# One PSUM bank more for the first chunks of a projection, three reordered vector steps, and a shared last scaling, in a two-layer hybrid decoder on eight cores

## The chip, the cores and the metric

The kernel runs on the eight cores of one Trainium2 chip. Every core computes one of the eight batch rows by itself; no core waits for another. The metric is the device time of the slowest core, in microseconds (us).

## What is computed

The reference is a trunk of two decoder layers over x of 8 x 4096 x 1024 in float32. Cut to what matters:

```python
for i in range(2):
    hn = rms_norm(h, norm_mix[i])
    # layer 0: causal means over 2/4/8/16 tokens, four groups of 256 channels, then a 256x256 product per group
    # layer 1: attention over a window of 128 keys, 16 query heads, 4 key/value heads, a sink per head, ALiBi bias
    h = h + mix(hn)
    hn = rms_norm(h, norm_ffn[i])
    u = hn @ w_in                       # 1024 -> 2 * 2816
    c = causal_depthwise_conv3(u) + conv_b
    a, g = c[..., :2816], c[..., 2816:]
    h = h + (a * silu(g)) @ w_out       # 2816 -> 1024
return rms_norm(h, norm_f)
```

## The kernel before

**Tiles and windows.** A core works in tiles of 512 tokens, with channels on the 128 partitions, so that h of a tile is eight chunks of 128 x 512 float32. There are NT = 8 tiles per layer and NF = 16 windows f: f = 0 to 7 are the feed-forward parts of layer 0, f = 8 to 15 those of layer 1. Each window runs the in-projection of its tile, the out-projection, and between them the token mixer of the next tile m = f + 1: pooling where m < 8 (`pool_window`, f = 0 to 6), attention where m >= 8 (`attention_window`, f = 7 to 14). Window 15 has no next tile. Three buffers `hb` hold h; h passes through DRAM between the layers. Weights are cast to bf16 once, kept in DRAM, and loaded by SyncE in pieces of up to 1 MB into four slots, in the order that the list `order` gives.

**Order.** Each engine runs its own program, written out by hand (`tensor_program`, `scalar_program`, `vector_program`, `gpsimd_program`, `sync_program`). Within an engine everything runs in the order written; engines are tied by semaphores. `v_t0` counts VectorE's finished convolution taps, `v_y` its additions of the out-projection into h, `v_v` the value tiles, `g_pn` GpSimd's normalised probabilities, `g_act` its gated products, `a_id` and so on ScalarE's steps.

**In-projection.** Window f has 44 chunks ch of 128 output channels, 8 matmuls each (line 327), written to PSUM bank ch % 6. Two chunks (a and gate) make a pair jj. For a pair, ScalarE applies the middle tap with bias (line 686), VectorE adds the two other taps from PSUM (line 898, four instructions), GpSimd adds the halo of the last tile (`fix`, line 1080), ScalarE takes silu (line 670) and GpSimd multiplies (`gate`, line 1090). From ch = 6, each even chunk waits until the taps of the pair three earlier are done. In windows f > 8 the final norm of tile f - 1 is unfinished when the in-projection begins: its last two matmuls stand behind chunks 1 and 3, and ScalarE computes `rsF` (lines 654 and 656) ahead of the first pair.

**Out-projection.** 8 output chunks d of 22 matmuls (line 368). In pooling windows and in the last window d alternates between banks 6 and 5; `out_first` interleaves the first 18 matmuls of d = 0, the first 18 of d = 1, then the last four of each. Chunk d >= 2 waits for `ffn_add(f, d - 2)` (line 904), VectorE's addition of the bank's old content into h.

**Pooling window.** VectorE's list is `pool_window` of the vector program: `pool_add` j = 0 to 5 (line 877), `ffn_add` 3, `pool_add` 6 and 7, `ffn_add` 4, four `ffn_in` (line 812: hn of the next in-projection, which need `rsN`), `ffn_add` 5, four `ffn_in`, `ffn_add` 6 and 7.

**Attention window.** 16 units u of four heads by 128 queries. In step st: TensorE computes scores of unit st (line 474), transposes unit st - 2 (line 495, after `g_pn`), and multiplies unit st - 3 by the values (line 509); matmuls of q, v and the out-projection are filled in between by `FILL` and `FILL_TO` in fixed numbers. VectorE runs `biased(st)` (line 941), `over(st - 1)` (reciprocal of the sum, line 957, after all four exponentials of st - 1), `maxima(st)` (line 949), then the rest; ScalarE runs `exps(st)` (line 728) after `maxima(st)`; GpSimd runs `over_den` (line 1182) after `over`. `values` (line 972) moves two value tiles at a time from bank 6, after `maxima` of steps 0 and 2. The chunk q5 is the next user of bank 6 and waits for all four value tiles (line 423). FILL puts one of q5's matmuls ahead of the transposes of unit 1.

**The end.** In window 15 ScalarE squares the eight finished chunks of h, TensorE sums them, ScalarE computes `rsF` (its first function needs a table load), VectorE scales all eight chunks (line 812) and ScalarE issues one store of 2 MB (line 632).

Of the kernel before, what the change touches and what calls it, by code (L numbers as in the profile page):

```python
# [46 lines left out]
P_G = 0  # L47
# [21 lines left out]
def build(S):  # L69
    NT = S // T  # L70
# [10 lines left out]
    with ExitStack() as es:  # L81
# [147 lines left out]

        Q_BANK = (2, 3, 7, 7, 7, 6, 7, 6)  # L230
# [15 lines left out]
        def sync_program():  # L246
# [27 lines left out]
            for i in range(NPIECE0, len(order)):  # L274
                kind, f, k = order[i]
                if kind == "in" and f == NT - 1 and k == 6:
                    for n in range(4):
                        if n == 3:
                            sp.wait_ge(pe_pm, 8 * NT)
                        sp.dma_start(out=tab[n][:, :, :], in_=tab_d[:, 1024 * n:1024 * n + 1024]).then_inc(l_tab, 16)  # L280
                off, ncols = COLS[kind, 0 if f < NT else 1, k]
                s = i % NSLOT
                piece_free(i - NSLOT)
                if i - NSLOT < NPIECE0:
                    sp.wait_ge(st_w[s], 16 * ((i - NSLOT) // NSLOT + 1))
                if f == 1:

                    j = i - NPIECE0
                    sp.wait_ge(st_w[j % NSLOT], 16 * (j // NSLOT + 1))
                if f == NT:  # L290
                    sp.wait_ge(l_cast, 16 * NCAST)
                sp.dma_start(out=wslot[s][:, 0:ncols], in_=wbf_d[:, off:off + ncols]).then_inc(l_w[s], 16)
            for i in range(3):
                sp.wait_ge(st_h[i], 16 * len(range(i, NF, 3)))


        def tensor_program():
# [14 lines left out]
            def in_projection(l, f):  # L312
                for j in range(11):
                    s, loaded, got = piece("in", f, j)
                    pe.wait_ge(loaded, got)
                    for sub in range(4):
                        ch = 4 * j + sub
                        k = 22 * f + ch // 2
                        if sub % 2 == 0 and ch >= 6:
                            pe.wait_ge(v_t0, 2 * (k - 3) + 2)  # L320
                        if ch == 4 and f > 0:

                            pe.wait_ge(v_y, 8 * f)
                        for kc in range(KC):
                            if ch == 0:
                                pe.wait_ge(v_hn, 8 * f + kc + 1)
                            mm = pe.matmul(ps[ch % 6][:, :], wslot[s][:, kc * 512 + sub * 128: kc * 512 + sub * 128 + 128],  # L327
                                           hn[:, kc, :], start=(kc == 0), stop=(kc == KC - 1))
                        mm.then_inc(pe_u, 1)
                        if f == 0 and ch in (1, 3, 5):  # L330
                            for c in {1: (0, 1, 2), 3: (3, 4, 5), 5: (6, 7)}[ch]:
                                norm_mm("P", 1, c)
                        if f > NT and ch in (1, 3):
                            norm_mm("F", f - 1, {1: 6, 3: 7}[ch])
# [9 lines left out]
            def out_mms(f, which):  # L344
                for d, kc in which:
                    b = y_bank(f, d)
                    s, loaded, got = piece("out", f, d)
                    if kc == 0:
                        pe.wait_ge(loaded, got)
                        if not attn_window(f):  # L350
                            if d == 0 and f > 0:
                                pe.wait_ge(v_y, 8 * f)
                            if d == 1:
                                pe.wait_ge(v_t0, 44 * f + 42)
# [51 lines left out]
            def q_mms(m, j, lo, hi):  # L406
                t = m - NT
                s, loaded, got = piece("q", m, j // 4)
                if lo == 0:
                    pe.wait_ge(loaded, got)  # L410

                    if j == 0:
                        pe.wait_ge(v_t0, 44 * (m - 1) + 40)
                    elif j == 2:
# [197 lines left out]
        def scalar_program():  # L612
# [10 lines left out]
            def store_h(f):  # L623
# [3 lines left out]
                else:  # L627
                    if f < NF - 1:
                        act.wait_ge(g_fin, 8 * (f - NT) + 8)
                    else:  # L630
                        act.wait_ge(v_fin, 8)
# [40 lines left out]
            def in_projection(l, f):  # L672

                out_at, in_at = (1, 9) if f <= NT else (12, 20)
                for jj in range(FC):
# [7 lines left out]
                    for ag in range(2):  # L683
                        ch = 2 * jj + ag
                        act.wait_ge(pe_u, 44 * f + ch + 1)
                        act.activation(out=TA[k % 4][:, ag, :], in_=ps[ch % 6][:, :], func=AF.Identity,  # L686
                                       bias=pc(cb_col(l, jj, ag)), scale=pc(cw_col(l, 2, jj, ag))).then_inc(a_id, 1)
                        if f % NT < NT - 1:
                            if f % NT > 0 and jj == 0 and ag == 0:
                                act.wait_ge(g_corr, 4 * (f % NT + l * (NT - 1)))  # L690
                            act.copy(ulast[l][:, :, ch], ps[ch % 6][:, 510:512]).then_inc(a_cs, 1)  # L691
# [98 lines left out]
            for f in range(NF):  # L790
# [6 lines left out]
                else:  # L797
                    for d in range(8):
                        act.wait_ge(v_y, 8 * f + d + 1)
                        square("F", f, d, d)  # L800
                    rstd("F", f)
            store_h(NF - 1)
# [6 lines left out]
        def vector_program():  # L809
# [76 lines left out]
            def taps(l, f, jj):  # L886
                k = 22 * f + jj
                for tap, done in ((1, v_t1), (0, v_t0)):
                    sh = 2 - tap
                    for ag in range(2):  # L890
# [7 lines left out]
                        dve.scalar_tensor_tensor(out=TA[k % 4][:, ag, sh:512], in0=ps[ch % 6][:, 0:512 - sh],  # L898
# [8 lines left out]
            def pool_window(f):  # L907
# [8 lines left out]
                for j in range(6):  # L916
                    pool_add(m, j)
                ffn_add(f, 3)
                for j in range(6, 8):
                    pool_add(m, j)  # L920
                ffn_add(f, 4)
                dve.wait_ge(v_hm, 8 * m + 8)
                for c in range(4):
                    ffn_in(m, c)
                ffn_add(f, 5)
                for c in range(4, 8):
# [47 lines left out]
            def attention_window(f):  # L974
# [5 lines left out]
                for st in range(19):  # L980
                    if st < 16:
                        biased(t, st)
                    if 1 <= st < 17:
                        over(t, st - 1)
                    if st < 16:
                        maxima(t, st)
                    if st in (0, 2):
                        values(t, st)
                        values(t, st + 1)
# [37 lines left out]
            for f in range(NF):  # L1027
# [24 lines left out]
                else:  # L1052
# [3 lines left out]
                    for c in range(8):  # L1056
# [3 lines left out]
        def gpsimd_program():  # L1060
# [49 lines left out]
            def final_scale(f, c):  # L1110
                pool.wait_ge(a_fg, 8 * (f - NT) + c + 1)
# [83 lines left out]
            for f in range(NF):  # L1195
# [8 lines left out]
                elif f + 1 < NF:  # L1204
# [3 lines left out]
                    for u in range(16):  # L1208
                        over_den(t, u)
                        if u + 3 < 16:  # L1210
                            sink(t, u + 3)

# [125 lines left out]
```

## Time and profile before

| what | value |
|---|---|
| median of the runs | 2592.15 us (2591.66 to 2592.65, two runs) |
| the profiled execution | 2589.63 us |
| its span, core 6 (slowest of 8) | 2588.6 us |
| spans of the other cores | 2578.5 to 2585.8 us |
| busy on core 6 | TensorE 93%, VectorE 68%, ScalarE 60%, GpSimd 42% |
| granted TensorE clock of core 6, mean | 0.974 |

Times of instructions are counted from the start of the span of core 6. The most windows take 122.6 us with pooling and about 185.5 us with attention. PE is TensorE's matmuls, DVE VectorE, ACT ScalarE, POOL GpSimd. A row's bracket gives how long the engine sat idle before it and which engine ended that.

### The profile page before, as it was taken

The numbers are of one execution on the slowest core, as the hardware profiler recorded it, in microseconds if no ns is written. First come the engines' busy times: TensorE is split into PE (matmuls) and PEld (weight loads), VectorE is DVE, ScalarE is ACT, GpSimd is POOL, SyncE is SP. The second block draws the span as 40 slices with busy tenths as digits, with TensorE's granted clock in tenths as the row PEclk, the third lists the DMA queues.
The fourth block names the chain that finished last, engine by engine and source line by source line (L and its number), as shares of the span: only waits on it lengthen the run. The fifth ranks groups of instructions, "written<-read, shape, count | busy, mean of one in ns | idle before, by whom it ended". The sixth has DMA issues, their size and how long they took to land.

```text
span 2588.6 us, 44317 instructions; the slowest of 8 cores (2578.5 to 2588.6 us)
## 1 busy us (share of the span) xinstructions
PE 2417.7 (93%) x12087; PEld 1074.2 (41%) x12328; DVE 1763.8 (68%) x2658; ACT 1548.0 (60%) x3481; POOL 1088.3 (42%) x1226
## 2 busy tenths in 40 slices
PE   2799999999999999999999999999999999999997
PEld 0334444444444444444444444344444444444443
DVE  5564858677776757758748748758668667577573
ACT  3444655555555555756756856856766767667562
POOL 2341727263544543413416415525434344344251
PEclk7778999999999999999999999999999999999999
DMA  9999968687776857345236245335245344343442
GB/s 228 156 222 234 211 186 218 187 207 211 184 219 172 224 160 260 107 155 201 87 129 212 92 131 196 101 135 204 90 140 188 106 150 172 115 175 106 132 169 100
DMA packets 63600, 431.65 MB, mean 167 GB/s; under 512 B 7168, under 2 KB 7168, under 8 KB 25472
## 3 DMA queue, kind: packets, MB, share of 16 engines
q1 hardware_dynamic: 51120, 327.57, 38.5%
q0 software_dynamic: 6192, 40.41, 11.5%
q10 hardware_dynamic: 6048, 60.82, 6.6%
q8 instruction: 108, 1.77, 0.3%
q14 instruction: 132, 1.08, 0.1%
HBM read 418.31 MB, written 73.40 MB: 190 GB/s over the span
## 4 chain that ended last, share of the span: by engine, by line
PE 68%; ACT 10%; DVE 8%; DMA 7%; issue 5%; POOL 1%; DVEq 0%; ACTq 0%; another core or an unknown queue 0%; SPq 0%; POOLq 0%
PE ps L327 41%; PE ps L368 15%; ACT win L728 8%; DVE nmax L949 5%; PE ps L570 4%; PE ps L310 3%; DMA wslot<-wbf 2%; DMA wslot<-wall 2%; PE ps L423 2%; DMA wbf<-wslot 1%; PE ps L529 1%; POOL win L1182 1%; PE ps L386 1%; ACT ta L686 1%; DVE win L941 1%
## 5 line engine op out<-in xcount | busy, mean ns | idle before, releaser
L327 PE MATMUL ps<-hn,wslot 128*128 128x512 bf16 x5521 | 1241.2, 384 | 40.0 <-DVE ta L898 18.3
L898 DVE SCALAR_TENSOR_TENSOR ta<-ps,par_s,ta 128x511 f32<-128x511 f32 (+1 forms) x1408 | 963.2, 743 | 270.7 <-ACT ulast L691 230.6
L327 PEld LDWEIGHTS ps<-hn,wslot 128*128 128x128 bf16 x5632 | 554.4, 99 | 720.0 <-issue 102.3
L686 ACT ACTIVATE ta<-ps,par_s 128x512 f32<-128x512 f32 x704 | 543.1, 777 | 460.7 <-PE ps L327 448.9
L368 PE MATMUL ps<-actb,wslot 128*128 128x512 bf16 x2739 | 682.9, 384 | 24.7 <-DVE h L904 12.3
L1090 POOL TENSOR_TENSOR actb<-ta 128x512 bf16<-128x512 f32 x352 | 451.6, 1283 | 414.3 <-ACT ta L670 409.2
L368 PEld LDWEIGHTS ps<-actb,wslot 128*128 128x128 bf16 x2816 | 258.8, 98 | 332.0 <-issue 90.3
L1080 POOL TENSOR_TENSOR ta<-ta,corr 128x4 f32<-128x4 f32 x308 | 100.6, 327 | 689.4 <-DVE ta L898 688.3
L1182 POOL TENSOR_TENSOR win<-win,rden 128x1024 bf16<-128x1024 f32 (+1 forms) x128 | 238.9, 1866 | 279.4 <-DVE rden L957 279.4
L638 ACT ACTIVATE sq<-h 128x512 bf16<-128x512 f32 x320 | 189.6, 623 | 230.7 <-PE ps L310 122.5
L728 ACT ACTIVATE win<-win,nmax 128x257 f32<-128x257 f32 (+1 forms) x512 | 252.6, 495 | 82.5 <-DVE nmax L949 82.4
L670 ACT ACTIVATE ta<-ta 128x512 f32<-128x512 f32 x352 | 223.7, 636 | 54.5 <-POOL ta L1080 48.4
L904 DVE TENSOR_TENSOR h<-ps,h 128x512 f32<-128x512 f32 x128 | 87.8, 686 | 150.8 <-PE ps L368 145.9
L1107 POOL TENSOR_TENSOR win<-win 128x527 f32<-128x527 f32 (+3 forms) x146 | 171.2, 1176 | 5.8 <-DVE win L812 5.1
L941 DVE SCALAR_TENSOR_TENSOR win<-ps,tab 128x512 f32<-128x512 f32 (+1 forms) x192 | 121.9, 677 | 72.0 <-PE ps L474 59.5
L949 DVE TENSOR_REDUCE nmax<-win 128x4 f32<-128x1028 f32 (+1 forms) x128 | 154.6, 1207 | 2.7 <-DVE win L941 1.7
L423 PE MATMUL ps<-mx,wslot 128*128 128x512 bf16 x488 | 127.0, 386 | 15.0 <-DVE vv L972 12.7
L310 PE MATMUL ps<-sq,ones_bf 128*128 128x512 bf16 x305 | 109.6, 389 | 28.8 <-ACT sq L638 27.3
L741 ACT COPY win<-ps 128x1024 bf16<-128x1024 bf16 (+1 forms) x128 | 125.6, 981 | 12.1 <-PE ps L495 12.0
L570 PE MATMUL ps<-hn,wslot 128*128 128x512 bf16 x504 | 119.1, 379 | 0.4
L812 DVE SCALAR_TENSOR_TENSOR hn<-h,par_s,rsN 128x512 bf16<-128x512 f32 x128 | 86.7, 747 | 45.4 <-ACT rsN L656 45.4
L997 DVE TENSOR_TENSOR h<-ps,h 128x512 f32<-128x512 f32 x64 | 44.3, 692 | 77.9 <-PE ps L570 77.9
(76 smaller groups left out, 1470.4 us busy)
## 6 DMA issues: line engine op xcount, KB each, us to landing
wslot<-wbf SPq DMA_DIRECT2D x205, 1024.0 KB, 5.7
wslot<-wbf SPq DMA_DIRECT2D x120, 704.0 KB, 4.3
wbf<-wall POOLq DMA_DIRECT2D x21, 1024.0 KB, 16.7
hmid<-h ACTq DMA_DIRECT2D x8, 2048.0 KB, 8.8
h<-hmid ACTq DMA_DIRECT2D x16, 1024.0 KB, 9.7
out<-h ACTq DMA_DIRECT2D x8, 2048.0 KB, 12.2
wslot<-wall POOLq DMA_DIRECT2D x11, 1024.0 KB, 25.2
wbf<-wslot SPq DMA_DIRECT2D x11, 1024.0 KB, 17.6
```

The source lines that it names most:

```text
L310: pe.matmul(ps[norm_bank(kind, f)][:, :], ones_bf[:, :], sqb[(8 * i + c) % 3][:, :], start=(c == 0), stop=(c == 7)).then_inc(pe_nrm, 1)
L327: mm = pe.matmul(ps[ch % 6][:, :], wslot[s][:, kc * 512 + sub * 128: kc * 512 + sub * 128 + 128], hn[:, kc, :], start=(kc == 0), stop=(kc ...
L368: mm = pe.matmul(ps[b][:, :], wslot[s][:, kc * 128:(kc + 1) * 128], actb[:, kc, :], start=(kc == 0), stop=(kc == FC - 1))
L570: mm = pe.matmul(ps[b][:, :], wslot[s][:, kc * 512 + (d % 4) * 128: kc * 512 + (d % 4) * 128 + 128], hn[:, kc, :], start=(kc == 0), stop=( ...
L638: act.activation(out=sqb[k % 3][:, :], in_=hb[f % 3][:, chunk, :], func=AF.Square).then_inc(a_sq, 1)
L670: act.activation(out=TA[k % 4][:, 1, :], in_=TA[k % 4][:, 1, :], func=AF.Silu).then_inc(a_silu, 1)
L686: act.activation(out=TA[k % 4][:, ag, :], in_=ps[ch % 6][:, :], func=AF.Identity, bias=pc(cb_col(l, jj, ag)), scale=pc(cw_col(l, 2, jj, ag ...
L728: act.activation(out=SC[n % 3][:, h, lo:257], in_=SC[n % 3][:, h, lo:257], func=AF.Exp, scale=-1.0, bias=nmax[:, n % 3, h:h + 1], accum_ou ...
L898: dve.scalar_tensor_tensor(out=TA[k % 4][:, ag, sh:512], in0=ps[ch % 6][:, 0:512 - sh], scalar=pc(cw_col(l, tap, jj, ag)), in1=TA[k % 4][: ...
L949: dve.tensor_reduce(out=nmax[:, n % 3, :], in_=SC[n % 3][:, :, keys(t, u):257], axis=mybir.AxisListType.X, op=ALU.min).then_inc(v_mn, 1)
L1090: pool.tensor_tensor(out=actb[:, jj, :], in0=TA[k % 4][:, 0, :], in1=TA[k % 4][:, 1, :], op=ALU.mult).then_inc(g_act, 1)
L1182: pool.tensor_tensor(out=PN[n % 2][:, :, lo:256], in0=SC[n % 3][:, :, lo:256], in1=r, op=ALU.mult).then_inc(g_pn, 1)
```

## The change

1. **Ring.** Chunks 0 to 6 of each in-projection go to banks 0 to 6; later ones to (ch - 1) % 6. Each chunk from 7 on waits for the taps of the pair that had its bank: chunk 7 for pair 0, 9 for 1, 11 for 2, 13 for 3, 14 for 4, and from 14 on as before. Because the last chunks shift by one bank, d = 1 of `out_first` waits for the taps of pair 21 in place of 20, and q1 for those of pair 20.
2. **Values.** In step 2 `values(t, 2)` and `values(t, 3)` stand ahead of `maxima(t, 2)`, behind `over(t, 1)`.
3. **Pooling window.** `ffn_add` 3 goes ahead of `pool_add` 5, and `ffn_add` 5 ahead of all eight `ffn_in`.
4. **Last tile.** A function of the logarithm's table runs ahead of the squares; ScalarE multiplies chunks 5 to 7 by the gain behind their squares; VectorE scales chunks 0 to 4; GpSimd multiplies 5 to 7 by `rsF`. Four stores: chunks 0 to 2 from ScalarE, 3 and 4, 5 and 6, and 7 from SyncE.

```diff
+        def u_bank(ch):
+            return ch if ch < 7 else (ch - 1) % 6
...
-                        k = 22 * f + ch // 2
-                        if sub % 2 == 0 and ch >= 6:
-                            pe.wait_ge(v_t0, 2 * (k - 3) + 2)
+                        if ch >= 7:
+                            was = ch - 7 if ch < 13 else ch - 6
+                            pe.wait_ge(v_t0, 44 * f + 2 * (was // 2) + 2)
...
                             if d == 1:
-                                pe.wait_ge(v_t0, 44 * f + 42)
+                                pe.wait_ge(v_t0, 44 * f + 44)
...
+                    elif j == 1:
+                        pe.wait_ge(v_t0, 44 * (m - 1) + 42)
...
-                for j in range(6):
+                for j in range(5):
                     pool_add(m, j)
                 ffn_add(f, 3)
-                for j in range(6, 8):
+                for j in range(5, 8):
                     pool_add(m, j)
                 ffn_add(f, 4)
+                ffn_add(f, 5)
                 dve.wait_ge(v_hm, 8 * m + 8)
-                for c in range(4):
-                    ffn_in(m, c)
-                ffn_add(f, 5)
-                for c in range(4, 8):
+                for c in range(8):
                     ffn_in(m, c)
...
+                    if st == 2:
+                        values(t, 2)
+                        values(t, 3)
                     if st < 16:
                         maxima(t, st)
-                    if st in (0, 2):
-                        values(t, st)
-                        values(t, st + 1)
+                    if st == 0:
+                        values(t, 0)
+                        values(t, 1)
...
+                    act.activation(out=lnt[:, :], in_=epst[:, 0:1], func=AF.Ln)
                     for d in range(8):
                         act.wait_ge(v_y, 8 * f + d + 1)
                         square("F", f, d, d)
+                        if d >= 5:
+                            act.wait_ge(a_sq, 8 * norm_no["F", f] + d + 1)
+                            act.activation(out=hb[f % 3][:, d, :], in_=hb[f % 3][:, d, :], func=AF.Identity,
+                                           scale=pc(P_G + 8 * GAIN["F", 1] + d)).then_inc(a_fg, 1)
                     rstd("F", f)
-            store_h(NF - 1)
+            act.wait_ge(v_fin, 3)
+            act.dma_start(out=out_d[NT - 1][:, 0:1536], in_=hb[(NF - 1) % 3][:, 0:3, :]).then_inc(st_h[(NF - 1) % 3], 16)
...
-                    for c in range(8):
+                    for c in range(5):
                         scaled("F", f, c, hb[f % 3][:, c, :], v_fin)
...
+                else:
+                    for c in range(5, 8):
+                        final_scale(f, c)
...
+            sp.wait_ge(v_fin, 5)
+            sp.dma_start(out=out_d[f - NT][:, 1536:2560], in_=hb[f % 3][:, 3:5, :]).then_inc(st_h[f % 3], 16)
+            sp.wait_ge(g_fin, 8 * (f - NT) + 2)
+            sp.dma_start(out=out_d[f - NT][:, 2560:3584], in_=hb[f % 3][:, 5:7, :]).then_inc(st_h[f % 3], 16)
+            sp.wait_ge(g_fin, 8 * (f - NT) + 3)
+            sp.dma_start(out=out_d[f - NT][:, 3584:4096], in_=hb[f % 3][:, 7, :]).then_inc(st_h[f % 3], 16)
```

## Rows read from the trace of the kernel before

**Rows 1.** Waits of PE, 1150 to 2589 us: total us, times, longest

```profile
PE ps L327 <- DVE ta L898: 13.0, 7, 1.9
...
PE ps L423 <- DVE vv L972: 11.5, 7, 1.7
```

**Rows 2.** The same view, 310 to 1000 us (pooling windows 1 to 6)

```profile
PE ps L368 <- DVE h L904: 9.0, 12, 1.4
```

**Rows 3.** Timeline, start of window 11's in-projection: start us, us, what [idle before it]

```profile
1725.79 20.45 PE L327 MATMUL ps<-hn,wslot 128*128 128x512 bf16 x93 [1.88 <-DVE ta L898]
...
1734.56 2.71 DVE L898 SCALAR_TENSOR_TENSOR ta<-ps,par_s,ta 128x511 f32<-128x511 f32 x4
```

**Rows 4.** Waits of PE, 60 to 130 us (window 0)

```profile
PE ps L327 <- DMA wslot<-wall: 7.7, 1, 7.7
```

**Rows 5.** Timeline, change from in- to out-projection in window 1

```profile
316.07 9.66 PE L368 MATMUL ps<-actb,wslot 128*128 128x512 bf16 x44
...
317.28 2.06 DVE L898 SCALAR_TENSOR_TENSOR ta<-ps,par_s,ta 128x511 f32<-128x511 f32 x3 [0.74 <-ACT ulast L691]
```

**Rows 6.** Timeline, second half of window 1's out-projection

```profile
345.32 0.68 DVE L904 TENSOR_TENSOR h<-ps,h 128x512 f32<-128x512 f32 x1
...
354.45 2.74 DVE L812 SCALAR_TENSOR_TENSOR hn<-h,par_s,rsN 128x512 bf16<-128x512 f32 x4 [5.86 <-ACT rsN L656]
357.11 0.69 DVE L904 TENSOR_TENSOR h<-ps,h 128x512 f32<-128x512 f32 x1
...
357.94 4.91 PE L368 MATMUL ps<-actb,wslot 128*128 128x512 bf16 x21 [1.06 <-DVE h L904]
...
362.69 2.54 PE L327 MATMUL ps<-hn,wslot 128*128 128x512 bf16 x11
```

**Rows 7.** Timeline, step 2 of window 11's attention

```profile
1809.57 0.18 DVE L957 RECIPROCAL rden<-den 128x4 f32<-128x4 f32 x1 [1.15 <-ACT win L728]
...
1809.74 1.22 DVE L949 TENSOR_REDUCE nmax<-win 128x4 f32<-128x1028 f32 x1
1809.96 1.89 POOL L1182 TENSOR_TENSOR win<-win,rden 128x1024 bf16<-128x1024 f32 x1 [1.71 <-DVE rden L957]
1810.88 0.74 DVE L972 TENSOR_TENSOR vv<-ps,par_s 128x256 bf16<-128x256 f32 x2
...
1811.54 1.28 DVE L941 SCALAR_TENSOR_TENSOR win<-ps,tab 128x512 f32<-128x512 f32 x2
...
1811.77 0.38 PE L423 MATMUL ps<-mx,wslot 128*128 128x512 bf16 x1 [1.72 <-DVE vv L972]
...
1812.10 0.61 PE L495 MATMUL ps<-ident,win 128*128 128x128 bf16 x8
```

**Rows 8.** Waits of DVE and of ACT, 1805 to 1865 us

```profile
DVE rden L957 <- ACT win L728: 9.3, 16, 1.7
...
ACT win L728 <- DVE nmax L949: 9.5, 15, 1.1
```

**Rows 9.** Timeline of the end

```profile
2573.91 1.28 ACT L654 ACT_TABLE_LOAD   x1 [0.66 <-PE ps L310]
...
2576.72 5.39 DVE L812 SCALAR_TENSOR_TENSOR h<-h,par_s,rsF 128x512 f32<-128x512 f32 x8 [4.24 <-ACT rsF L656]
2582.18 0.34 ACTq L632 DMA_DIRECT2D out<-h  x1
```

**Rows 10.** Groups by line on GpSimd: count | busy us, mean ns of one; timeline at 33 us

```profile
L1113 POOL TENSOR_TENSOR h<-h,rsF 128x512 f32<-128x512 f32 x56 | 71.2, 1272 | 0.0
...
33.04 4.57 POOL L1107 TENSOR_TENSOR actb<-actb 128x527 f32<-128x527 f32 x3
33.65 1.56 DVE L846 TENSOR_TENSOR actb<-actb 128x527 f32<-128x527 f32 x1
```

**Rows 11.** DMA issues by line: count, KB each, median us to landing

```profile
par_s<-par SPq DMA_DIRECT2D x1, 382.0 KB, 3.3
```

**Rows 12.** The page: granted clock in tenths, 40 slices of 64.7 us

```profile
PEclk7778999999999999999999999999999999999999
```

More of the change, by code:

```diff
@@ L292, in sync_program @@
                 sp.dma_start(out=wslot[s][:, 0:ncols], in_=wbf_d[:, off:off + ncols]).then_inc(l_w[s], 16)
+            f = NF - 1
+            sp.wait_ge(v_fin, 5)
[4 more added lines that the diff above has]
+            sp.dma_start(out=out_d[f - NT][:, 3584:4096], in_=hb[f % 3][:, 7, :]).then_inc(st_h[f % 3], 16)
             for i in range(3):
-                sp.wait_ge(st_h[i], 16 * len(range(i, NF, 3)))
+                sp.wait_ge(st_h[i], 16 * (len(range(i, NF, 3)) + (3 if i == f % 3 else 0)))
         def tensor_program():
@@ L326, in in_projection @@
                                 pe.wait_ge(v_hn, 8 * f + kc + 1)
-                            mm = pe.matmul(ps[ch % 6][:, :], wslot[s][:, kc * 512 + sub * 128: kc * 512 + sub * 128 + 128],
+                            mm = pe.matmul(ps[u_bank(ch)][:, :], wslot[s][:, kc * 512 + sub * 128: kc * 512 + sub * 128 + 128],
                                            hn[:, kc, :], start=(kc == 0), stop=(kc == KC - 1))
@@ L627, in store_h @@
                 else:
[L628 to L631, printed above, removed]
+                    act.wait_ge(g_fin, 8 * (f - NT) + 8)
                     act.dma_start(out=out_d[f - NT], in_=hb[f % 3][:, :, :]).then_inc(st_h[f % 3], 16)
@@ L685, in in_projection @@
                         act.wait_ge(pe_u, 44 * f + ch + 1)
-                        act.activation(out=TA[k % 4][:, ag, :], in_=ps[ch % 6][:, :], func=AF.Identity,
+                        act.activation(out=TA[k % 4][:, ag, :], in_=ps[u_bank(ch)][:, :], func=AF.Identity,
                                        bias=pc(cb_col(l, jj, ag)), scale=pc(cw_col(l, 2, jj, ag))).then_inc(a_id, 1)
@@ L690, in in_projection @@
                                 act.wait_ge(g_corr, 4 * (f % NT + l * (NT - 1)))
-                            act.copy(ulast[l][:, :, ch], ps[ch % 6][:, 510:512]).then_inc(a_cs, 1)
+                            act.copy(ulast[l][:, :, ch], ps[u_bank(ch)][:, 510:512]).then_inc(a_cs, 1)
                     if jj > 0:
@@ L897, in taps @@
                             dve.wait_ge(v_t1, 2 * k + ag + 1)
-                        dve.scalar_tensor_tensor(out=TA[k % 4][:, ag, sh:512], in0=ps[ch % 6][:, 0:512 - sh],
+                        dve.scalar_tensor_tensor(out=TA[k % 4][:, ag, sh:512], in0=ps[u_bank(ch)][:, 0:512 - sh],
                                                  scalar=pc(cw_col(l, tap, jj, ag)), in1=TA[k % 4][:, ag, sh:512],
@@ L1110, in final_scale @@
             def final_scale(f, c):
-                pool.wait_ge(a_fg, 8 * (f - NT) + c + 1)
+                pool.wait_ge(a_fg, 8 * (f - NT) + c + 1 - (5 if f == NF - 1 else 0))
                 pool.wait_ge(a_rs, norm_no["F", f] + 1)
```

## The prediction
> **What bounds the kernel now.** I read the page first: TensorE is busy for 93% of the span, so what a change can win is in TensorE's waits, and in the head and the tail of the span. The second view is therefore the waits of PE, cut by kind of window. Three sources stand out. In-projection waits for taps: 13.0 us in 7 waits of at most 1.9 us, all from 1150 us on [rows 1]; these are windows 9 to 15. The chunk q5 waits for the value tiles: 11.5 us in 7 waits [rows 1]. The out-projection of the pooling windows waits for VectorE's additions: 9.0 us in 12 waits [rows 2], two per window. The third view is the timeline around one wait of each kind, and it decides the forecast, because it shows what stands behind the wait. For the attention windows I add the waits of DVE and ACT, to learn whether TensorE or another engine sets the pace.
>
> **Ring, windows 9 to 15.** Chunk 6 sat idle 1.88 us until pair 0's taps came [rows 3]. A matmul takes (362.69 - 357.94) / 22 = 0.216 us from start to start [rows 6], a chunk of eight 1.73 us. With bank 6, chunk 6 runs in that gap and chunk 7 waits the remaining 0.15 us, so chunk 7 starts when chunk 6 did. Chunks 9, 11 and 13 then need pairs 1, 2 and 3 at the very times at which 8, 10 and 12 needed them. Chunk 14 is the test: the ring is six again there, and pair 4 is needed 1.73 us sooner. It started at 1725.79 + 8 x 1.73 = 1739.6 and would now start at 1737.9. Pair 4's four taps ended at 1734.56 + 2.71 = 1737.3 [rows 3]. That leaves 0.6 us, so the gain is kept. VectorE needs 2.71 us for a pair where TensorE needs 3.46, so later pairs only gain slack. Seven times 1.73 is 12.1 us.
>
> **Ring, elsewhere.** In window 0 the same gap is followed by a wait of 7.7 us for a weight load [rows 4]; the load is not started by the chunk gained, so I count nothing there (bounds 0 and 1.7). In windows 1 to 7 and 8 no chunk waits for taps, and nothing changes. The last bank is the cost: d = 1 of the out-projection now waits for pair 21. Its first matmul stands 18 x 0.216 = 3.9 us behind 316.07, at 319.96, and pair 21's last tap ends at 317.28 + 2.06 = 319.34 [rows 5]. The cover is 0.6 us, so the cost is nothing; were the taps a microsecond late, each of the windows 1 to 6 and 15 would pay 0.4 us. In attention windows q1 stands behind k and q0, 5.2 us after the in-projection, and pair 20 is long done.
>
> **Additions, windows 1 to 6.** The adds 3 and 5 have their inputs early. Add 5 ran at 357.11, behind four hn chunks [rows 6], although VectorE had been idle 5.86 us before these [rows 6] and chunk d = 5 was finished by about 352, the 22 matmuls of d = 6 ahead of 356.9. Moved into that idle time it costs hn nothing. Add 3 at 345.32 likewise has a hole ahead of it while VectorE waits for ScalarE. TensorE's two waits, 1.06 us [rows 6] and about 9.0 / 6 - 1.06 = 0.4 us, go. What is late next? hn: with `rsN` 0.4 us sooner eight chunks of 2.74 / 4 = 0.685 us run from 354.05 to 359.5, and the next in-projection starts at 362.69 - 1.5 = 361.2. It does not wait. So I take all of the 9.0 us [rows 2], with 7 as the lower end. In window 0 TensorE runs slower (granted clock 0.7 to 0.8 until about 259 us, between the levels 1.2 and 2.4 GHz [rows 12]) and has no such waits.
>
> **Values, eight attention windows.** Here the intended gain looks like 8 x 1.2 us, since q5 waits 1.72 us [rows 7] and `maxima` of 1.22 us stands ahead of the tiles. The rows around it say otherwise. q5's one matmul at 1811.77 is followed at 1812.10 by the transposes of unit 1, which need GpSimd's product, finished at 1809.96 + 1.89 = 1811.85 [rows 7]. Another matmul sooner, TensorE would just wait 0.25 us after that product, at 1812.1 again. The gap moves from q5 to the transposes. And the place where the values go is expensive. In 60 us ScalarE waits 15 times for `maxima` and VectorE 16 times for the exponentials [rows 8]: maxima, four exponentials, reciprocal, next maxima is a closed loop without slack, and it runs the window through all sixteen units, with TensorE waiting at each set of transposes. Before, the values ran beside the exponentials (from 1810.88), which the next reciprocal has to await anyway. Now they stand between the reciprocal (1809.57) and the maxima (1809.74) [rows 7], so every later unit comes later by their length, 1811.54 - 1810.88 = 0.66 us [rows 7]. Bounds: -1.1 (the stall of q5 is recovered, the loop has slack) and +0.74. I take +0.66, 8 times, +5.3 us.
>
> **The end.** The table load of 1.28 us [rows 9] goes off the path, since the function of the same table runs before the squares; later functions leave it in place, as in the attention windows. Against it stands the scaling of chunk 7 behind its square, about 0.15 us later than the sum arrives. So the scaling starts 1.1 us sooner, at 2575.6. VectorE alone needed 5.39 us for eight, 0.67 each [rows 9]. Now it has five, 3.4 us, and GpSimd three of 1.27, 3.8 us [rows 10]. Both read two operands from SBUF. At 33 us such pairs ran side by side: a VectorE addition took 1.56 us and three of GpSimd 4.57 us, 1.52 each [rows 10], so the two take turns; two instructions of 0.67 and some 1.0 us filled 1.5. I put 90% of the sum 3.4 + 3.8 on the path, 6.5 us. VectorE's fifth is then done at 2582.1, as its eighth was before. The stores: 2 MB from 2582.18 landed at 2588.6, 6.4 us [rows 9]; 382 KB take 3.3 us [rows 11]; by a line between them the last 1.25 MB take about 4.9 us, and the first 0.75 MB is on its way before. End at 2582.2 + 4.9 = 2587.1, gain 1.4 us. Bounds: 4.1 (no taking of turns, scaling done at 2579.5) and -0.5 (four stores as long as one, issued later).
>
> Two statements of the Trainium skill bear on this. Its page "SBUF — State Buffer", section "SBUF: two separate sides", has the pair of ports that VectorE and GpSimd share as an exclusive lock held for a whole instruction; by that the full 7.2 us stand on the path and the gain is 0.7 us, where the row gives slightly less than the sum. Its page "ScalarE: Activation LUTs", section "What ACT_TABLE_LOAD costs", adds a drain of about 1.4 us to the load of 1.28; the sum would then gain 1.4 us more, but the load here follows the end of the sum, and the logarithm follows the load at once, so the trace shows no such drain.
>
> **Sum.** -12.1 - 9.0 + 5.3 - 1.4 = -17.2 us. The profiled execution took 2589.63 us, so it would take 2572.4. The median of the runs lies 2.5 us above it; that gives 2575.0.
>
> **Rivals.**
> A. The stall of q5 is recovered and the loop has slack: -1.14 x 8 = -9.1 in place of +5.3, 2560.6. For it: TensorE is 93% busy and q5's wait is the longest of its window. Against: the transposes right behind, and the waits of the loop. Chance 0.09.
> B. The ring only shifts the wait: in the changed kernel chunk 14 finds pair 4 late and gives the 1.73 us back, seven times: 2587.1. Against it stand the 0.6 us worked out. Chance 0.08.
> C. VectorE and GpSimd don't take turns at the end: 2572.3. Chance 0.15.
> D. Slower than before: the low grant of the beginning lasts longer. At 0.8 [rows 12] a matmul takes 25% more than at 1.00. The grant rose near 259 us; with fewer holes in TensorE's stream it could rise later. It decides from 17.2 / 0.25 = 69 us of longer hold; held to the end of window 2, some 220 us more, it costs 55 us: 2630. For it: the low grant is there in the trace. Against: once up it stays at 0.9 or more through 36 slices in which TensorE is nearly always busy, and the first window, where the grant changes, hardly changes. Chance 0.03.
> The forecast itself has 0.65.
>
> **How the numbers follow.** The range must hold the forecast and C, with bounds of the end (-2.7, +1.9), of the additions (+2), of the values (+0.6) and of window 0 (-1.7), and one or two microseconds for weight loads that come late on some core: 2566 to 2582. A, B and D lie outside, 0.20. The change would have to win 52 us to be faster by over 2%, about what a measurement of this kernel can tell from no change; no case does. D reaches slower by over 2% only if it lasts longer still. Faster 0.01, within 2% 0.98, slower 0.01.
>
> **What would show it.** Right: the waits of L327 for taps shrink from 1.9 to under 0.2 us in windows 9 to 15, none at chunk 14; the waits of L368 for h between 310 and 1000 us are gone and a pooling window takes 121.1 us in place of 122.6; q5's wait shrinks to about 0.6 us but the transposes of unit 1 wait about 1.1 us, and the reciprocal-to-reciprocal time is 4.4 us once per window and 3.7 otherwise; windows from scores 0 to the last transposes last 0.7 us longer; at the end VectorE's and GpSimd's scalings last near 1.5 us each where they overlap. Wrong: transposes of unit 15 that come no later than before relative to scores 0, or a new wait of L327 or of d = 1.

## The result, and the profile after

The changed kernel takes 2571.25 us, median of its runs, against 2592.15 us. Some executions of either kernel, at a lower granted clock on one or both dies, are over 1.5% longer; the medians here are over all runs, the ratios over the others alone, whose medians are 2567.4 and 2591.3 us. That ratio is 0.9923, 95% interval 0.9904 to 0.9941, so the gain is 20 us, between 15 and 25. The forecast was 2575.0 us. The profiled execution has a span of 2563.9 us on its slowest core, number 4.

The waits of PE after the pooling windows, from 1140 us to the end, in the order engine, line, releaser, total us, times, longest (L339 is the in-projection, L437 q5, L509 the transposes, L380 the out-projection, L321 the sums of squares):

```profile
PE ps L509 <- POOL win L1203: 24.1, 37, 1.2
PE ps L321 <- ACT sq L649: 4.9, 8, 1.5
...
PE ps L437 <- DVE vv L989: 3.0, 7, 0.5
PE ps L339 <- DVE ta L917: 0.8, 5, 0.2
```

The view of before that [rows 1] come from has for the transposes (L495 there):

```profile
PE ps L495 <- POOL win L1182: 12.4, 25, 0.9
```

The 13.0 us in which the in-projection waited for taps [rows 1] are 0.8 us. The 11.5 us of q5 [rows 1] are 3.0 us, but the transposes now wait for GpSimd for 24.1 us, where they waited for 12.4. q5 and transposes together: 23.9 us before, 27.1 us after. That sum is the thing to read: one name in the list of waits has shrunk and its neighbour has grown by more.

The in-projection of window 11, timeline of PE:

```profile
1702.25 5.34 PE L339 MATMUL ps<-hn,wslot 128*128 128x512 bf16 x24
1707.75 8.58 PE L339 MATMUL ps<-hn,wslot 128*128 128x512 bf16 x39 [0.16 <-DVE ta L917]
```

Behind the second sum there are 24 matmuls in a row, chunks 4, 5 and 6, and chunk 7 waits 0.16 us. In [rows 3] chunk 6 waited 1.88 us. No other wait follows, so chunk 14 finds its bank free. The last three of the four taps of pair 4, which it needs, and its eight matmuls:

```profile
1717.18 2.05 DVE L917 SCALAR_TENSOR_TENSOR ta<-ps,par_s,ta 128x511 f32<-128x511 f32 x3
...
1719.84 1.89 PE L339 MATMUL ps<-hn,wslot 128*128 128x512 bf16 x8
```

The taps end at 1719.23 and the chunk starts at 1719.84: 0.6 us, as forecast.

A pooling window on core 5, from one in-projection's first matmul to the next (columns: us, busy time and count of PE, PEld, DVE, ACT, POOL, granted clock, DMA share, GB/s):

```profile
475.40:596.30 120.90, 120.90 (x561) 54.80 (x560) 88.53 (x132) 68.57 (x140) 62.13 (x71) 1.00 0.76 205
```

TensorE is busy through all 120.90 us. Before, the same window of the same core took 122.6.

Step 2 of window 13's attention, timeline:

```profile
1974.93 0.18 DVE L974 RECIPROCAL rden<-den 128x4 f32<-128x4 f32 x1 [1.15 <-ACT win L739]
1975.03 0.76 DVE L989 TENSOR_TENSOR vv<-ps,par_s 128x256 bf16<-128x256 f32 x2
...
1975.32 1.89 POOL L1203 TENSOR_TENSOR win<-win,rden 128x1024 bf16<-128x1024 f32 x1 [1.43 <-DVE rden L974]
1975.70 1.21 DVE L966 TENSOR_REDUCE nmax<-win 128x4 f32<-128x1028 f32 x1
1975.93 0.38 PE L437 MATMUL ps<-mx,wslot 128*128 128x512 bf16 x1 [0.24 <-DVE vv L989]
...
1977.46 0.61 PE L509 MATMUL ps<-ident,win 128*128 128x128 bf16 x8 [1.15 <-POOL win L1203]
...
1979.26 0.18 DVE L974 RECIPROCAL rden<-den 128x4 f32<-128x4 f32 x1 [1.15 <-ACT win L739]
```

These rows answer [rows 7]. The values now stand between reciprocal and minimum, the minimum starts 0.77 us behind the reciprocal in place of 0.17, and the next reciprocal comes 4.33 us later where 3.74 is usual. q5 waits 0.24 us in place of 1.72. Right behind it the transposes wait 1.15 us, until 0.25 us after GpSimd's product (1975.32 + 1.89), exactly as they stood to it in [rows 7].

The end, timeline:

```profile
2549.82 0.38 PE L321 MATMUL ps<-sq,ones_bf 128*128 128x512 bf16 x1 [1.50 <-ACT sq L649]
2550.40 0.67 ACT L665 ACTIVATE rsF<-ps,epst 128x512 f32<-128x512 f32 x1
...
2551.89 6.51 DVE L831 SCALAR_TENSOR_TENSOR h<-h,par_s,rsF 128x512 f32<-128x512 f32 x5 [2.99 <-ACT rsF L667]
2551.93 4.59 POOL L1134 TENSOR_TENSOR h<-h,rsF 128x512 f32<-128x512 f32 x3 [37.77 <-ACT rsF L667]
2557.15 0.34 ACTq L821 DMA_DIRECT2D out<-h  x1
2558.47 0.34 SPq L299 DMA_DIRECT2D out<-h  x1
2558.90 0.51 SPq L301 DMA_DIRECT2D out<-h  x1
2559.50 1.17 SPq L303 DMA_DIRECT2D out<-h  x1
```

The table load of [rows 9] is gone from the path. But VectorE needs 6.51 us for five chunks where it needed 5.39 for eight, and GpSimd 1.53 us for each of its three, where [rows 10] has 1.27. VectorE's third chunk, still beside GpSimd, and its fourth, alone:

```profile
2555.33 1.74 DVE L831 SCALAR_TENSOR_TENSOR h<-h,par_s,rsF 128x512 f32<-128x512 f32 x1
2556.99 0.74 DVE L831 SCALAR_TENSOR_TENSOR h<-h,par_s,rsF 128x512 f32<-128x512 f32 x1
```

From the start of the last sum to the end of the span it is 14.1 us (2563.9 - 2549.8), before 15.2 on core 6 and 15.5 on core 4.

By windows, from the first in-projection matmul of one to that of the next, as most cores show it (window 15: the median of the cores):

| windows | before | after | difference | times |
|---|---|---|---|---|
| 2 to 6 (1 in part under the low clock) | 122.6 | 120.9 | -1.7 | 6 |
| 7, 8 | 177.4, 183.2 | 178.0, 183.8 | +0.6 | 2 |
| 9, 12, 13 | 185.5 | 184.4 | -1.1 | 3 |
| 10, 11 | 186.0, 186.1 | 184.8, 184.9 | -1.2 | 2 |
| 14 | 183.8 | 182.6 | -1.2 | 1 |
| 15 to the end of the span | 135.0 | 132.2 | -2.8 | 1 |

That makes -18.7 us. The two profiled spans differ by 24.7 us. Of the other 6 us, 3.5 lie in window 0 and 0.9 in window 1: core 6 of before was granted a clock of 0.81 until about 259 us [rows 12], core 4 of after a mean of 0.97 from 130 us and 1.00 from 190 us on. The rest is scattered over single windows of the two cores, in late weight loads and short falls of the clock. How long the low grant lasts differs from execution to execution of one kernel, as an experiment below shows.

### The profile page after: what moved, and what is told of

Its sections match the earlier page's. It is cut to its first block, busy times and chain, and to the rows that moved or that the text cites. A ratio compares the mean times of both kernels' runs of the same rounds, so it can differ in the third digit from the quotient of the medians.

```text
span 2563.9 us, 44870 instructions; the slowest of 8 cores (2558.5 to 2563.9 us)
## 1 busy us (share of the span) xinstructions
PE 2416.0 (94%) x12328; PEld 1069.6 (42%) x12328; DVE 1760.5 (69%) x2655; ACT 1549.5 (60%) x3485; POOL 1093.2 (43%) x1229
## 3 DMA queue, kind: packets, MB, share of 16 engines
q0 software_dynamic: 6192, 40.41, 11.7%
## 4 chain that ended last, share of the span: by engine, by line
PE 69%; ACT 9%; DMA 8%; DVE 8%; issue 3%; POOL 1%; DVEq 0%; ACTq 0%; SPq 0%; POOLq 0%
PE ps L339 42%; PE ps L380 15%; ACT win L739 8%; DVE nmax L966 5%; PE ps L584 4%; DMA wslot<-wall 3%; DMA wslot<-wbf 3%; PE ps L321 3%; PE ps L437 2%; DMA wbf<-wslot 2%; POOL win L1203 1%; PE ps L543 1%; DVE win L958 1%; PE ps L398 1%; ACT ta L697 1%
## 5 line engine op out<-in xcount | busy, mean ns | idle before, releaser
L339 PE MATMUL ps<-hn,wslot 128*128 128x512 bf16 x5632 | 1236.9, 381 | 35.2 <-DMA wslot<-wall 14.4
L339 PEld LDWEIGHTS ps<-hn,wslot 128*128 128x128 bf16 x5632 | 552.1, 98 | 713.8 <-issue 62.4
L380 PE MATMUL ps<-actb,wslot 128*128 128x512 bf16 x2816 | 685.6, 380 | 10.6 <-DMA wslot<-wall 5.3
L380 PEld LDWEIGHTS ps<-actb,wslot 128*128 128x128 bf16 x2816 | 257.0, 98 | 316.6 <-issue 53.2
L321 PE MATMUL ps<-sq,ones_bf 128*128 128x512 bf16 x320 | 114.2, 386 | 27.1 <-ACT sq L649 25.1
L437 PE MATMUL ps<-mx,wslot 128*128 128x512 bf16 x512 | 133.3, 386 | 3.0 <-DVE vv L989 3.0
L509 PE MATMUL ps<-ident,win 128*128 128x128 bf16 x1008 | 76.9, 218 | 32.1 <-POOL win L1203 27.5
## 6 DMA issues: line engine op xcount, KB each, us to landing
out<-h ACTq DMA_DIRECT2D x7, 2048.0 KB, 10.9
```

The source lines that it names most:

```text
L321: pe.matmul(ps[norm_bank(kind, f)][:, :], ones_bf[:, :], sqb[(8 * i + c) % 3][:, :], start=(c == 0), stop=(c == 7)).then_inc(pe_nrm, 1)
L339: mm = pe.matmul(ps[u_bank(ch)][:, :], wslot[s][:, kc * 512 + sub * 128: kc * 512 + sub * 128 + 128], hn[:, kc, :], start=(kc == 0), stop= ...
L380: mm = pe.matmul(ps[b][:, :], wslot[s][:, kc * 128:(kc + 1) * 128], actb[:, kc, :], start=(kc == 0), stop=(kc == FC - 1))
```

## The experiments

Durations of windows repeat within 0.1 us on most cores and executions, where no weight load is late and the clock doesn't fall, while the time of a whole run moves by several us, at times by 25. So the parts are judged by the windows in their traces, and only the last kernel by repeated timing.

### The value step alone

The kernel before with this edit:

```diff
+                    if st == 2:
+                        values(t, 2)
+                        values(t, 3)
                     if st < 16:
                         maxima(t, st)
-                    if st in (0, 2):
-                        values(t, st)
-                        values(t, st + 1)
+                    if st == 0:
+                        values(t, 0)
+                        values(t, 1)
```

> The kernel before with only the value step moved ahead of the minimum of step 2. Closed loop (the forecast): every attention window gets longer by 0.6 to 0.7 us, since the value additions stand between reciprocal and minimum once per window; in window 8 the in-projections start 183.2 us apart before, 183.8 here; from the first scores to the last transposes 64.3 us become 64.9; q5 waits 0.5 us in place of 1.7, and the transposes of unit 1 wait 1.1 us. Span about 5 us longer. Rival (the stall of q5 was a loss of its own): the window gets shorter by 1.1 us, 182.1 us, and the span about 9 us shorter.

Measured: 2595.83 us in one run, 2592.65 for the kernel before on the same chip. Window 7 takes 178.0 us in place of 177.4, window 8 183.7 in place of 183.2, windows 9, 12 and 13 mostly 186.1 in place of 185.5. Waits of PE, 1150 us to the end:

```profile
PE ps L495 <- POOL win L1185: 24.8, 38, 1.2
PE ps L327 <- DVE ta L898: 13.0, 7, 1.9
...
PE ps L423 <- DVE vv L972: 2.9, 7, 0.5
```

and VectorE in step 2 of window 11:

```profile
1812.64 0.18 DVE L957 RECIPROCAL rden<-den 128x4 f32<-128x4 f32 x1 [1.15 <-ACT win L728]
1812.74 0.75 DVE L972 TENSOR_TENSOR vv<-ps,par_s 128x256 bf16<-128x256 f32 x2
1813.41 1.21 DVE L949 TENSOR_REDUCE nmax<-win 128x4 f32<-128x1028 f32 x1
...
1816.97 0.18 DVE L957 RECIPROCAL rden<-den 128x4 f32<-128x4 f32 x1 [1.15 <-ACT win L728]
```

q5's wait fell by 8.6 us in sum, the transposes' rose by 12.4, and every attention window is about 0.6 us longer: 4.33 us from reciprocal to reciprocal, once. The step by itself makes the windows longer, and rival A falls.

### The ring alone

The kernel before with `u_bank` and the waits that go with it (chunks, d = 1, q1), nothing else. Cut:

```diff
-                        k = 22 * f + ch // 2
-                        if sub % 2 == 0 and ch >= 6:
-                            pe.wait_ge(v_t0, 2 * (k - 3) + 2)
+                        if ch >= 7:
+                            was = ch - 7 if ch < 13 else ch - 6
+                            pe.wait_ge(v_t0, 44 * f + 2 * (was // 2) + 2)
```

> The kernel before with only the seven banks. Forecast: windows 9 to 15 each 1.73 us shorter, so that attention windows take 183.8 us in place of 185.5; no wait at chunk 14; pooling windows and window 8 unchanged (122.6 and 183.2 us). Rival (the chunk is given back at chunk 14): a wait of up to 1.7 us at chunk 14 and windows of 185.5 us as before.

Measured: 2579.92 us in one run, 12.7 below the kernel before. Windows 9, 12 and 13 take 183.7 us on most cores, 10 and 11 184.3 (before 186.0), 14 182.0 (before 183.8), window 7 177.4, window 8 183.1, pooling windows 122.6 where no weight load is late. Waits of PE on core 6 from 1130 us:

```profile
PE ps L430 <- DVE vv L979: 11.3, 7, 1.7
...
PE ps L332 <- DVE ta L905: 0.8, 5, 0.2
```

Each window from 9 on is 1.8 us shorter. The wait at chunk 14 doesn't come; rival B falls. q5 waits as before, which shows that the two don't touch.

### The additions alone

The kernel before with this edit:

```diff
-                for j in range(6):
+                for j in range(5):
                     pool_add(m, j)
                 ffn_add(f, 3)
-                for j in range(6, 8):
+                for j in range(5, 8):
                     pool_add(m, j)
                 ffn_add(f, 4)
+                ffn_add(f, 5)
                 dve.wait_ge(v_hm, 8 * m + 8)
-                for c in range(4):
-                    ffn_in(m, c)
-                ffn_add(f, 5)
-                for c in range(4, 8):
+                for c in range(8):
                     ffn_in(m, c)
```

> The kernel before with only the two additions moved. If the trace of after is due to them alone: pooling windows 2 to 6 take 120.9 us in place of 122.6 (0.50 us from addition 3, 1.23 us from addition 5), TensorE waits for nothing there, attention windows stay at 185.5 us. If instead the ring had a share in the 1.7 us (the forecast had counted 1.5 for the additions), pooling windows take 121.1 us or more.

Measured: 2583.92 us in one run, 8.7 below before. Pooling windows take 120.9 us where no weight load is late, attention windows as long as before. On core 7, whose windows 2 to 6 are 121.0, 121.6 and three times 120.9, the one wait between 353 and 959 us is for a weight load:

```profile
PE ps L327 <- DMA wslot<-wbf: 0.6, 1, 0.6
```

So the 1.7 us per pooling window are the additions' alone.

### The values one place further up

The changed kernel with

```diff
+                    if st == 2:
+                        values(t, 2)
+                        values(t, 3)
                     if 1 <= st < 17:
                         over(t, st - 1)
-                    if st == 2:
-                        values(t, 2)
-                        values(t, 3)
                     if st < 16:
                         maxima(t, st)
```

> The changed kernel with the value additions one place further up, ahead of the reciprocal of unit 1, where VectorE sat idle for 1.15 us. Closed loop: the 0.66 us fit into that idle time, the window's cost goes, attention windows 183.8 us in place of 184.4 and window 8 183.2 in place of 183.8, span some 5 us shorter than the changed kernel; q5 waits for nothing but the transposes of unit 1 take over, so nothing is won beyond that. Rival (TensorE's stall counts by itself): with q5 free of its wait the window is shorter than before the change by a further 1.1 us, 182.1 us in window 8. A second rival (order on VectorE does not matter): 184.4 us as in the changed kernel.

Measured: 2567.17 us in the profiled run. On most cores windows 7 and 8 take 177.4 and 183.1 us and windows 9, 12 and 13 183.7, so that there the 0.6 to 0.7 us of the value step are gone and the ring's gain stays. Windows 11 and 14 don't fit as well, see below. VectorE on core 0 in window 13, and the waits of PE on that core from 1130 us:

```profile
1977.48 0.74 DVE L989 TENSOR_TENSOR vv<-ps,par_s 128x256 bf16<-128x256 f32 x2
1978.71 0.18 DVE L974 RECIPROCAL rden<-den 128x4 f32<-128x4 f32 x1 [0.49 <-ACT win L739]
1978.88 1.22 DVE L966 TENSOR_REDUCE nmax<-win 128x4 f32<-128x1028 f32 x1
```

```profile
PE ps L509 <- POOL win L1203: 25.1, 31, 1.8
```

There is no row for q5 and the values any more. The same two instructions have moved by one place, into time in which VectorE waited for ScalarE. With q5 wholly free the windows are as long as with q5's 1.7 us wait in the run with the ring alone: 183.7 us in both. The wait of q5 was never worth anything, which is the forecast's claim in its plainest form.

Window 11 takes 184.7 us or more here, where the ring alone has 184.3; on cores 2 and 4 two of its reciprocals lie 4.1 us apart, and why isn't shown. Window 14 takes 182.0 us on one core, as with the ring alone, and about 183.0 on seven. Core 4 is one of the seven; step 2 of its window 14, and the same time by the view of busy time (columns as above):

```profile
2347.61 0.75 PE L509 MATMUL ps<-ident,win 128*128 128x128 bf16 x8 [1.84 <-POOL win L1203]
...
2348.00:2351.60 3.60, 3.60 (x15) 1.07 (x12) 1.39 (x2) 3.41 (x11) 2.03 (x2) 0.54 0.01 2
```

Behind the wait of 1.84 us the granted clock fell to 0.5, the level of 1.2 GHz, for about 3 us, and the window is 1.1 us longer. The traces of all kernels have this at the same place in some attention windows: 8 of 64 (eight cores, eight windows) before, 7 in the changed kernel, 7 with the ring alone, 16 here and 9 in the last kernel below. It costs 0.8 to 1.1 us in the kernel before, but only 0.4 to 0.6 in the changed one. So the value step gives a little of its cost back. Whether its place changes how often the clock falls can't be told from one profile of each.

### VectorE scales all of the last tile

The changed kernel without ScalarE's and GpSimd's part of the last scaling:

```diff
-                        if d >= 5:
-                            act.wait_ge(a_sq, 8 * norm_no["F", f] + d + 1)
-                            act.activation(out=hb[f % 3][:, d, :], in_=hb[f % 3][:, d, :], func=AF.Identity,
-                                           scale=pc(P_G + 8 * GAIN["F", 1] + d)).then_inc(a_fg, 1)
...
-                    for c in range(5):
+                    for c in range(8):
                         scaled("F", f, c, hb[f % 3][:, c, :], v_fin)
...
-                else:
-                    for c in range(5, 8):
-                        final_scale(f, c)
```

and the last two stores waiting for VectorE's seventh and eighth.

> The changed kernel, but VectorE scales all eight chunks of the last tile; GpSimd's three and ScalarE's three are gone, the four stores stay. Taking turns (the forecast): VectorE's eight take 5.4 us where five beside GpSimd's three took 6.5, so the time from the start of the last summing matmul to the end of the span falls from 14.1 us to between 11 and 12.5 us. Rival (the shared scaling is worth having, and its length has another cause): 14.1 us or more.

This is read on core 4 (span 2555.1 us, granted clock 0.986), since cores 0 to 3 were granted 0.954 to 0.964 in this execution:

```profile
2544.26 0.38 PE L321 MATMUL ps<-sq,ones_bf 128*128 128x512 bf16 x1 [1.50 <-ACT sq L649]
...
2546.30 5.39 DVE L827 SCALAR_TENSOR_TENSOR h<-h,par_s,rsF 128x512 f32<-128x512 f32 x8 [2.96 <-ACT rsF L667]
2548.46 0.34 ACTq L817 DMA_DIRECT2D out<-h  x1
...
2551.76 0.33 SPq L303 DMA_DIRECT2D out<-h  x1
```

Eight chunks take 5.39 us, and the end comes 10.8 us after the last sum's start (2555.1 - 2544.3), 3.3 sooner than with the shared scaling. That is somewhat more than expected (11 to 12.5). GpSimd's help was a loss: the two take 6.51 us for what VectorE does in 5.39. The first store goes out 4.2 us behind the sum in place of 7.3, and the last one 7.5 in place of 9.7, so the shared scaling delayed the stores as well.

### The table load back on the path

The changed kernel without its early function:

```diff
-                    act.activation(out=lnt[:, :], in_=epst[:, 0:1], func=AF.Ln)
```

> The changed kernel without the early function of the logarithm's table, so that the table load comes back onto the path. If a load costs what the trace shows, the time from the last summing matmul to the end of the span rises from 14.1 us by 1.3 us or less, to 15.4. Rival (a drain of about 1.4 us goes with every load, as the Trainium skill's page ScalarE: Activation LUTs states): to 16.8 us.

Core 4:

```profile
2555.63 0.38 PE L321 MATMUL ps<-sq,ones_bf 128*128 128x512 bf16 x1 [1.51 <-ACT sq L649]
2556.32 1.28 ACT L665 ACT_TABLE_LOAD   x1
2557.61 0.69 ACT L665 ACTIVATE rsF<-ps,epst 128x512 f32<-128x512 f32 x1
```

The logarithm starts 1.98 us behind the sum where it started 0.58 behind it, so the load costs 1.4 us, and the end comes at 15.6 us in place of 14.1 (core 4, span 2571.2). That sides with the trace's 1.28 us. A drain of about 1.4 us on top of it, which the Trainium skill's page "ScalarE: Activation LUTs" ("What ACT_TABLE_LOAD costs") would add, would by an estimate from its figure have given 16.8 us; it does not show here. The run as a whole took 2591.05 us, and not because of the end. On core 0, whose span is 2589.3 us, the stretches from 60 us on read (columns as above):

```profile
60.00:230.00 170.00, 137.23 (x556) 57.83 (x568) 97.14 (x140) 74.10 (x152) 60.70 (x62) 0.89 1.01 196
230.00:400.00 170.00, 167.37 (x630) 69.90 (x643) 103.47 (x153) 78.70 (x163) 69.95 (x82) 0.81 0.68 189
400.00:800.00 400.00, 398.02 (x1815) 181.18 (x1851) 298.91 (x447) 229.58 (x474) 215.32 (x246) 1.00 0.79 205
```

The granted clock stays at 0.81, between the levels 1.2 and 2.4 GHz, to 400 us, with TensorE busy nearly all the time. Window 1 takes 147.1 us and window 2 125.3, where core 5 in the trace of after has 123.6 and 120.9. That is 28 us, with nothing in the program that asks for it.

### One store in place of four

As the run with VectorE scaling all eight, but without SyncE's three stores and with

```diff
-            act.wait_ge(v_fin, 3)
-            act.dma_start(out=out_d[NT - 1][:, 0:1536], in_=hb[(NF - 1) % 3][:, 0:3, :])
+            act.wait_ge(v_fin, 8)
+            act.dma_start(out=out_d[NT - 1], in_=hb[(NF - 1) % 3][:, :, :])
```

> As the run with VectorE scaling all eight chunks, but with the one store of 2 MB of the kernel before. If the early table is worth 1.3 us by itself: from the last summing matmul to the end of the span 13.9 us in place of 15.2 of before, and the difference to the run with four stores is what the stores are worth, 1.5 to 3 us. Rival (the stores are worth nothing, since what is left at the end is a fixed landing time): within 0.3 us of the run with four stores.

Measured on core 4 (span 2564.7 us):

```profile
2550.55 0.38 PE L314 MATMUL ps<-sq,ones_bf 128*128 128x512 bf16 x1 [1.50 <-ACT sq L642]
...
2558.05 0.34 ACTq L810 DMA_DIRECT2D out<-h  x1
```

The end comes at 14.1 us, so the four stores are worth 3.3 us with the same scaling. 2 MB take 6.6 us from issue to the end, a last 256 KB with the rest on its way 3.3. With the 15.5 us of before on this core the end splits as follows: table load -1.4, four stores -3.3, sharing with GpSimd +3.3.

### Both repairs together

The changed kernel with the values ahead of the reciprocal and VectorE scaling all eight chunks.

> The changed kernel with both repairs: value additions ahead of the reciprocal, and the last scaling by VectorE alone with four stores. From the single parts: 8 x 0.66 + 2 = some 7 us below the changed kernel, 27 us below the kernel before, ratio 0.9895 to it. If the single parts don't add, the ratio is that of the changed kernel, 0.992.

Measured in five rounds: 2563.09 us, median, ratio to the kernel before 0.9895, interval 0.9878 to 0.9911. The gain over the kernel before is 27 us, as expected from the parts. That it is 7 us more than the change's is a comparison of two ratios with overlapping intervals; the windows show it more sharply: 177.4, 183.1 and 183.7 us as in the run with the values further up, and 10.9 to 11.7 us from the last sum to the end where the changed kernel has 14.0 to 14.9.

## Why the prediction was right, and where it was off

**Ring, windows 9 to 15.** Forecast -1.73 us each with 0.15 us left as a wait; measured 0.16 left and -1.8 alone. Chunk 14 came in time, with the 0.6 us forecast.

**Ring, elsewhere.** No cost at d = 1: TensorE never waits in the pooling window of core 5. None at q1: with the ring alone windows 7 and 8 are as long as before, and from 1130 us on q1's line waits for no taps.

**Additions.** This term was mis-sized: forecast 1.5 us per window, 9.0 in all, measured 1.7, some 10 in all. The step that failed was to take the sum of the waits for what they cost. The wait for addition 3 in window 1 of before, beside the 1.06 us of [rows 6]:

```profile
346.14 1.24 PE L368 MATMUL ps<-actb,wslot 128*128 128x512 bf16 x5 [0.34 <-DVE h L904]
```

Counted from the window's start, the matmuls behind these two waits come 0.51 and 1.22 us sooner without them (window 3, core 5). The idle times say 0.34 and 1.06. A matmul's row lasts 0.38 us, while in a full stream the next one starts 0.216 us behind it; idle time counted from the row's end leaves out the difference, 0.16 us at each wait.

**Values.** Forecast +0.66 us in each of eight windows against the intended -1.1; measured about +0.6. The mechanism is shown from both sides, once by the step alone and once by the same instructions in VectorE's idle time.

**The end.** Forecast -1.4 us, measured -0.4 to -1.5 by core, -1.1 in the middle. VectorE's five beside GpSimd's three took the 6.5 us forecast, though one by one VectorE's took 1.74 to 1.85 us beside GpSimd's, where the forecast had near 1.5. The sum came out near by luck, for two of its parts were wrong and cancel. The forecast had -1.1 for the table load, +1.1 for the shared scaling and -1.5 for the stores; the runs show -1.4, +3.3 and -3.3. It counted the sharing only until VectorE's last chunk, and missed that the early stores go out later by it. It took the time from SyncE's first issue to the end for 4.9 us; it is 5.4, with a second and third issue of 0.51 and 1.17 us.

**The sum.** -17.2 us against -20. The parts as measured give 7 x 1.8 + 6 x 1.7 + 1.1 - 8 x 0.6 = 19.1 us, the table of windows 18.7. The forecast was 1.9 us below the parts: 1.2 in the additions, 0.5 in the ring, 0.5 in the values, and 0.3 the other way at the end. The medians 2567.4 and 2591.3 us lie 24 us apart; what they have above these 19 us is not taken apart here, and the traces put some of it into windows 0 and 1. Rivals A and B fell by the runs with one part alone, C by the 6.51 us.

**Rival D.** A low grant that lasts longer exists; that fewer holes in TensorE's stream bring it about was not tested. The run without the early table shows it on core 0: a low grant held to 400 us, worth 28 us. The run with VectorE scaling all eight has it longer still. Windows 1 and 2 of its core 2 are 147.0 us each, of which window 1 reads:

```profile
233.00:380.00 147.00, 147.00 (x561) 60.91 (x560) 90.06 (x132) 68.25 (x140) 61.28 (x71) 0.81 0.65 178
```

With window 3, 125.4 us, that makes 54 us against core 5 of after, near the 55 of the rival. And on cores 0 and 1 of that run the grant fell to 0.81 again late, from about 2240 us to the end, which speaks against the forecast's argument that it stays up once it has risen. The change doesn't need the low grant, and its own profiled execution shows no core held at 0.81; but executions of both kernels meet it now and then. Seven of the changed kernel's 41 times lie between 2588 and 2593 us, some 25 above the bulk at 2564 to 2570, and four of 40 of the kernel before between 2606 and 2613, some 18 above its own. In each of the seven, one to four cores are over 20 us longer than most others, with a granted clock of 0.971 to 0.979 over the whole run. Whether the change makes it more frequent can't be told from such counts, and no kernel here was made to test it. It stays open, with what begins and ends the low grant.

## What to carry to other kernels

A wait is worth what comes behind it. Before a wait is removed, read the next two instructions of the same engine: if one of them waits for a loop of other engines, as the transposes did, the wait only moves. In such a loop look at the idle time of each engine, and put other work there: two instructions moved one place up on VectorE cost 0.6 us per window, and one place further up gave them back. And where two engines both read two inputs from SBUF, measure the pair before work is split: five chunks with help took longer than eight without.

## What the runs showed of the hardware

VectorE and GpSimd, each with two float32 inputs in SBUF, slow each other down to near taking turns: GpSimd 1.53 us on average for an instruction that takes 1.27 beside taps that read PSUM, VectorE 1.74 to 1.85 us for one that takes 0.74 alone, and eight chunks in 6.51 us where the two alone would need 3.4 and 3.8. Summed these are 7.2, so it is a little less than strict turns. By the lock on the shared ports that the Trainium skill's page "SBUF — State Buffer" describes ("SBUF: two separate sides") it would be the full sum; the measurement decides. Three stores issued by SyncE within a microsecond took 0.34, 0.51 and 1.17 us to issue, while spaced by VectorE's pace each took 0.34.
